# Adding the causal mask of prompt attention with an identity matmul in the scores' accumulation group

**Profiler page.** The page is one execution under the profiler, slowest core; times in us unless marked ns, Lnnn a source line. Parts: engine busy times, 40 slices in busy tenths (PEclk is TensorE's granted clock), DMA queues, the critical chain, the costliest instruction groups (busy, mean ns, idle before and its releaser), DMA issues. The chain is left out here.

```text
span 2078.4 us, 40295 instructions
## 1 busy us (share of the span) xinstructions
PE 1826.7 (88%) x13011; PEld 1669.8 (80%) x13011; DVE 1153.2 (55%) x3279; ACT 806.3 (39%) x2208; POOL 379.9 (18%) x823
## 2 busy tenths in 40 slices
PE   5499999999999675998999999999999688888598
PEld 4399999999999564998889898898989666665398
DVE  4443544443443354246767667676677566666533
ACT  5333333333333223033534435344353356666401
POOL 1021221221221121011312213122131100101101
PEclk8699999999999776999999999999999888989699
DMA  4213113113211134222011120111200267777522
GB/s 118 64 32 65 31 33 65 34 30 65 34 30 15 39 88 131 78 103 87 26 50 32 31 63 12 51 32 31 63 12 11 82 228 257 257 243 241 157 73 84
DMA packets 157012, 165.21 MB, mean 79 GB/s; under 512 B 12314, under 2 KB 134266, under 8 KB 156914
## 3 DMA queue, kind: packets, MB, share of 16 engines
q1 hardware_dynamic: 152610, 159.85, 26.2%
q0 software_dynamic: 1184, 4.23, 0.8%
q10 hardware_dynamic: 3120, 0.01, 0.1%
HBM read 138.69 MB, written 25.37 MB: 79 GB/s over the span
## 5 line engine op out<-in xcount | busy, mean ns | idle before, releaser
L809 PE MATMUL PS<-WH,XH 128*128 128x384 f32 (+3 forms) x1152 | 369.4, 321 | 1.8 <-DVE WORK L731 1.8
L809 PE MATMUL PS<-WL,XH 128*128 128x384 f32 (+3 forms) x1152 | 356.9, 310 | 0.0
L809 PE MATMUL PS<-WH,XL 128*128 128x384 f32 (+3 forms) x1152 | 356.6, 310 | 0.0
L809 PEld LDWEIGHTS PS<-WH,XH 128*128 128x128 f32 (+1 forms) x1152 | 208.1, 181 | 6.6 <-DVE WORK L731 2.2
L809 PEld LDWEIGHTS PS<-WL,XH 128*128 128x128 f32 (+1 forms) x1152 | 208.2, 181 | 4.1
L809 PEld LDWEIGHTS PS<-WH,XL 128*128 128x128 f32 (+1 forms) x1152 | 207.8, 180 | 4.6
L1432 PE MATMUL PS<-WH,XH 128*128 128x256 f32 (+1 forms) x576 | 166.2, 289 | 34.4 <-DVE WL L1305 28.6
L1831 PE MATMUL PS<-WH,XH 128*128 128x256 f32 (+1 forms) x576 | 173.6, 301 | 2.3 <-ACT WORK L1586 2.1
L1831 PE MATMUL PD<-WH,XH 128*128 128x256 f32 (+1 forms) x576 | 169.4, 294 | 2.9 <-PEq L142 2.9
L1831 PE MATMUL PS<-WL,XH 128*128 128x256 f32 (+1 forms) x576 | 167.4, 291 | 0.0
L1831 PE MATMUL PS<-WH,XL 128*128 128x256 f32 (+1 forms) x576 | 167.0, 290 | 0.0
(11 more groups left out here) (335 smaller groups left out, 4411.3 us busy)
## 6 DMA issues: line engine op xcount, KB each, us to landing
RAW<-in_cache_k SPq DMA_DIRECT2D x64, 512.0 KB, 4.5
WORK<-in_cache_v SPq DMA_DIRECT2D x64, 512.0 KB, 4.4
RAW<-in_w_in_a SPq DMA_DIRECT2D x40, 512.0 KB, 6.3
RAW<-in_w_in_b SPq DMA_DIRECT2D x16, 512.0 KB, 6.3
RAW<-in_w_kv SPq DMA_DIRECT2D x16, 512.0 KB, 5.2
out<-WORK SPq DMA_DIRECT2D x16, 512.0 KB, 2.9
WORK<-in_x_prompt SPq DMA_DIRECT2D x8, 512.0 KB, 4.9
WORK<-d_G SPq DMA_DIRECT2D x8, 512.0 KB
```

The lines of the kernel that those rows point to most:

```text
L809: last = nc.tensor.matmul(bank[0:rows, 0:n], x[:, k, tt], reg(w)[:, k, :], start=(i == 0), stop=(i == 3 * KT - 1))
```

**Timings so far.**

- measured time: 2087.41 us (2084.3 to 2087.43, three runs)
- profiled execution: span from the first to the last instruction: 2078.4 us
- TensorE matmuls, busy: 1826.7 us, 88%
- TensorE weight loads, busy: 1669.8 us, 80%
- VectorE, busy: 1153.2 us, 55%
- ScalarE, busy: 806.3 us, 39%
- GpSimd, busy: 379.9 us, 18%
- mean granted TensorE clock: 0.928 of full

**Reference program.**

```python
def diff_mix(q, k_parts, v_parts, masks, lam):
    scores = []
    for kp, mk in zip(k_parts, masks):
        s = jnp.einsum('bqhcd,bkhcd->bhcqk', q, kp).astype(F32) * ATTN_SCALE
        if mk is not None:
            s = jnp.where(mk, s, -jnp.inf)
        scores.append(s)
    p = jax.nn.softmax(jnp.concatenate(scores, axis=-1), axis=-1)
    w = p[:, :, 0] - lam * p[:, :, 1]
    ...
def attend(q, lam):
    qb = ...                        # blocks of 128 queries
    def one(args):
        qi, start = args
        qpos = start + jnp.arange(Q_BLOCK)
        mask = qpos[:, None] >= kpos[None, :]
        return diff_mix(qi, (k_new,), (v_new,), (mask,), lam)
```

**Modification.** The identity and the mask are copied once, at the start of the phase, into a new buffer of the matmul's type by ScalarE. For each tile and component a matmul with the identity as weights and the mask as moving operand (128 rows, 128 columns) accumulates the mask onto the diagonal block as the last of the group. VectorE's addition goes. The work area is smaller by 60 elements a partition to make room.

```diff
         def attention_phase():
-            take = area(AREA - 2 * SEQ)
+            take = area(AREA - 2 * SEQ - 60)
...
+            MASK = phase_tensor("MASK", [P, 2, P], F32R)
+            IDR, MBR = MASK[:, 0, :], MASK[:, 1, :]
+            masked = sem("c_mask")
...
+                    act.activation(IDR, ident, ACT.Copy)
+                    act.activation(MBR, cst[:, C_MB:C_MB + P], ACT.Copy).then_inc(masked, 1)
...
                                     dve.wait_ge(sc, 2 * (NT * h + t) + c + 1)
-                                    links.link(v.tensor_tensor(S[c][:, n - P:n], S[c][:, n - P:n],
-                                                               cst[:, C_MB:C_MB + P], ALU.add))
                                     links.link(v.tensor_reduce(mx[:, c:c + 1], S[c][:, 0:n], AX, ALU.max, negate=True))
...
-                    heads(dve, sweep1, sweep2, tail, links, 9 + 8 * 2 * 2 + 16)
+                    heads(dve, sweep1, sweep2, tail, links, 9 + 8 * 2 + 16)
...
                     def scores(h, t):
                         width = (t // 2 + 1) * 2 * P
+                        diagonal = slice(t * P, (t + 1) * P)
                         for c in range(2):
...
                                 for q, k in ((QTH, KTH), (QTH, KTL), (QTL, KTH)):
                                     x = nc.tensor.matmul(S[c][:, kk], q[rows, t * P:(t + 1) * P], k[rows, kk],
-                                                         start=(i == 0), stop=(i == 2))
+                                                         start=(i == 0), stop=(i == 2 and kk.stop < width))
                                     i += 1
+
+                            x = nc.tensor.matmul(S[c][:, diagonal], IDR, MBR, start=False, stop=True)
                             x.then_inc(sc, 1)
...
+                    pe.wait_ge(masked, 1)
                     def sweep1(h, before):
```

**Outcome.** Slower: a run takes 1.8% more time than it did.

The changed kernel took 2120.62 us (median of four runs, 2114.27 to 2136.52) against 2086.09 us (median of four, of which three gave the 2087.41 above): the ratio is 1.0181, with a 95% interval of 1.0156 to 1.0206. It is slower by 34.5 us. Its profiled execution took 2114.27 us, with a span of 2112.6 us, 34.2 us longer than the span before. The four executions of the changed kernel took 2114.27, 2119.22, 2122.02 and 2136.52 us at mean granted clocks of 0.935, 0.932, 0.933 and 0.923, so the profiled one is the fastest and the one with the highest clock.

The account below looks back on a forecast made before the run. TensorE was taken to bound the attention phase, waiting on the softmax chain. 15 + 23 - 9 - 3 = 26 us, taken as 23 because some vanishes in remaining waits, gave 2110 us, between 2092 and 2126.

Parts of the forecast that it names:

- The main cause: Attention scores: the 128-row identity matmul between the components stops their halves running together, about 3 us a head, 23 us in all.
- the price of a component by itself: Attention scores: 6 matmuls of 512 columns need 1.4 us one after another, at 256 columns in 0.11 us.
- The price of the mask matmuls: TensorE in attention: 128 added matmuls of 128x128 at 0.12 us each, 15 us.
- What comes back: Attention: shorter TensorE waits on the softmax chain give about 9 us over 8 heads, less slow clock 3 us.
- what vanishes in waits: Attention: some of the summed 26 us disappears inside TensorE's remaining waits, so 23 us was taken.
- The way to the other side: Attention: halves still pair, mask matmuls fall mostly into waits, stands and slow clock go, 2076 us; faster by over 0.2%: 0.14.

**Why the prediction was right in direction and range, and where its sum was off.**

**The main cause, as forecast.** The prediction said that a matmul over all rows, put between the two components' scores, would end their running side by side, and so it was. The two components' scores contract over 64 rows in different halves of TensorE's array and ran side by side. The identity matmul uses all 128 rows, stood between them, and ended that. With the same 128 mask matmuls moved behind both components' scores the kernel took 2080.2 us in place of 2120.6: this place alone costs 40.4 us, more than the whole net loss of 34.5 us. With each mask matmul left between the components but held to its component's own 64 rows, which leaves half of the queries without a mask, it took 2070.4 us. The prediction gave this term 23 us. The term that was mis-sized rests on the price of a component by itself, taken at the pace of a dense stream: 6 passes of 512 columns in 1.4 us. In the trace after, in tile 2 (the third 128 queries of a head), a component's three passes take 0.89 us, twice that is 1.78: the first pass holds 0.34 us until the second and the last 0.32 until the mask, where 512 columns pass in 0.23. The two components side by side took 0.94 us before. So 0.84 us went in this tile, where 0.45 was forecast.

The Trainium skill, "TensorEngine Tiling (Array Packing)", Key Properties, says that changing the tiling mode, and not just the tile, drains TensorE. The traces agree for the step into the mask matmul: it is 0.32 us where that matmul uses all 128 rows, and 0.23 us where it uses its component's 64 rows (1079.87 to 1080.10 in the trace of the run with 64-row masks). The 0.34 us of a first pass stands behind a change of mode in every run, so no run parts it from other causes.

**The price of the mask matmuls: mechanism right, size off.** They were put at 0.12 us each, from a stream of 16 matmuls of the same size, 15 us in all. With both masks behind the scores the kernel took 22.2 us longer than with no mask at all, 0.17 us each. In their original place they take 0.26 us until the next component's first pass and 0.17 us until the transposes.

**What comes back: the stands about right, the whole too small, the clock by another way.** The forecast was 9 us from shorter waits, and 3 from the clock because shorter stands would leave less slow clock behind them; 22.6 us of waits was taken as the most that a shorter chain can give. Without any mask TensorE stood 9.6 us less in the phase than in the kernel before (17.9 in place of 27.6 us), close to the 9. But the phase was 19.2 us shorter, the granted clock stayed at 0.98, and the median time fell by 25.9 us, from 2084.0 to 2058.1. So the additions were worth more than the stands showed, and these two traces show no gain by the clock. Where TensorE is fuller, with the matmuls in their original place, putting the addition back on VectorE as well cost 11.7 us.

In the trace of the changed kernel TensorE stood 17.9 us less than before, and its granted clock was 1.00 of full in place of 0.98, about 13 us of 660 (an estimate from two rounded means). This came in part from the added work itself, which filled stands: TensorE's waits for ScalarE's exponential and for VectorE's combined weights were 22.6 us before, 16.3 with no mask at all, and 10.4 with the mask matmuls. How much of the clock belongs to the change is less firm, as the traced execution, with a mean clock of 0.935 over its whole span, was the highest of four (0.923 to 0.935; thirteen of the kernel before had 0.924 to 0.930).

**The sum.** In steps of measured runs: 2084.0 with VectorE's additions, 2058.1 without any mask, 2080.2 with mask matmuls behind both components, 2120.6 with each between them: -25.9, +22.2, +40.4. The forecast was -12, +15, +23, less 3 for what vanishes in waits. The measured steps add up to 36.6 us; the 34.5 of the direct comparison differ because the kernel before took 2086.1 us there. All three terms were too small, and the errors partly cancelled: 23 us forecast, 34.5 measured. That the time fell into the stated range, 2092 to 2126 us, was therefore in part luck: with 40.4 us for the lost pairs and the other terms as forecast, the sum would have given about 2128 us.

**The way to the other side.** The prediction named it: halves that still run together, mask matmuls mostly in waits, 2076 us. The changed kernel did not take it, but the same matmuls issued two lines later did, at 2080.2 us, 0.3% under the kernel before (ratio 0.9971, interval 0.9955 to 0.9987).

**What stays open.** The 40.4 us contain both the side-by-side running that was lost and the two changes between 64 and 128 rows that each tile has more; they were not run apart. In tile 2 the timelines give 1.03 us for both (2.21 us in the changed kernel, 1.18 with both masks behind the scores), of which 3 x 0.23 = 0.69 us is a component's plain streaming. And of what VectorE's additions were worth, the traces put 9.6 us in stands and 9.6 us in matmuls that follow each other more closely at the same granted clock; what held them back before, and the rest up to the 25.9 us of the medians, was not settled.

**What to carry to other kernels.**

Look in the timeline for TensorE rows that hold two matmuls at once: products that contract over half of the array may already be running in pairs. A matmul over all rows put between them can cost far more than its columns: here 0.49 us each between the pair (2120.6 against 2058.1 us with none, over 128) and 0.17 us behind it. So place it behind the pair, or in the same rows. The stands of the engine that bounds the time are a first price for work taken off the engine that it waits for, but can be too low: here 9.6 us less standing came with a phase 19.2 us shorter. Work moved onto the bounding engine fills the same stands.

**What the runs showed of the hardware that was not expected.**

The second component's matmuls stand behind all of the first one's in the program, with a wait of their own, yet in tile 0 of the kernel before both components' first passes stand in one row of 0.39 us, 0.23 us ahead of the first component's second pass (timeline of TensorE):

```profile
1154.10 0.39 PE L1846 MATMUL PD<-WH,QTR 64*128 64x256 f32 x2
1154.33 0.29 PE L1846 MATMUL PD<-WL,QTR 64*128 64x256 f32 x2
```

So in the trace a matmul in one half of the rows starts ahead of earlier ones in the other half. The Trainium skill, "TensorE: Matmul & The Clock Gate", Part 3: Packing small matmuls, says that matmuls in different row groups run concurrently, and here the traces agree (6 matmuls of 512 columns in 0.94 us, where six steps of 0.23 us would be 1.38). It also says that matmuls start and end strictly in program order; the starts recorded here differ from that, and the measurement decides.

Narrow matmuls were not the trouble: two mask matmuls of 128 columns in their own halves took 0.17 us together (1080.10 to 1080.27), two over the full array 0.28 us (1085.48 to 1085.76).
